# An S5 state walk re-split between VectorE and GpSimd, with its powers in PSUM, and one modulation row moved

## The chip, the cores and the metric

The kernel runs on the 8 cores of one Trainium2 chip. The time is device time in microseconds (us) of the slowest core; lower is better. The engines are named PE (TensorE), DVE (VectorE), ACT (ScalarE), POOL (GpSimd) and SP (SyncE, which issues most weight loads). PSUM is the memory that PE writes to, in banks of 512 fp32 columns; SBUF is the main on-chip memory.

## What is computed

One layer of a hybrid backbone, in fp32, on 512 latent tokens with 256 context tokens, model width 1024. The parts around the change are the S5 mixer (a complex diagonal recurrence, in both directions, 32 groups with 64 states each), the adaLN modulation and the long convolution:

```
mx = (silu(c) @ ada_w + ada_b).reshape(b, 6, 1, 1024)      # six modulation rows
hx = rmsnorm(x) * (1 + mx[:, 1]) + mx[:, 0];  zx = hx @ w_in
bu = einsum('gpn,blgn->blgp', b_bar, u);  bu[:, 0] += lam_bar * h0
h[t] = lam_bar * h[t - 1] + bu[t]                          # complex, by associative scan, two directions
y_x  = real(c_mat h_f) + real(c_mat h_b) reversed + d * u  # s5
s_x  = gelu(y_x) * sigmoid(gelu(y_x) @ w_glu)
e_x  = g2 * long_conv(g1 * long_conv(v))                   # hyena, by spectra
x = x + mx[:, 2] * (merge of attention, s_x, e_x with gates) @ w_out
x = x + mx[:, 5] * swiglu(rmsnorm(x) * (1 + mx[:, 4]) + mx[:, 3])
return rmsnorm(x, final_norm)
```

## The kernel before

Each core owns 64 of the 512 latent tokens and writes their output. The program is written by hand, engine by engine, with semaphores (`s[...]`, `ends`, `taken`, `bank_free`) between them; nothing is scheduled by a tool, so each engine's order is the order of its code.

**The S5 stage.** The 4 x 2 x 8 = 64 state groups that lie on the free axis (`NST`) are worked in four quarters of 16. For a quarter PE makes `BT`, `WT`, the chunk products `S` and the token products `Bu`; ACT copies the latter into `bu` (`tokens_in`). On DVE `block_sums(q)` (L1866) combines the chunk products with the powers 8, 16 and 32 of lambda into `Tsum` and counts `s["sums"]`. Then comes the walk, `own_states`, made of steps `advance(o, last, b, e)`: o = last x lambda^e + b, complex, as a product `z` with the real part, a product `w` with the imaginary part in two halves (real and imaginary parts swapped), the sum `z + w`, and the sum with `b`. A walk has one step with e = 64, one with 128, two with 256, seven chunk steps with e = 8 and eight token steps with e = 1. The token steps have 8 columns for each of 16 elements a quarter: 128 elements for one quarter, 384 for three. The others have 5, 3 or 1 columns.

DVE walks quarters 1 to 3 at once (`own_states(1)`, L1902), after its four block sums; GpSimd walks quarter 0 (`own_states(0)`, L2236), from `s["sums"]` = 1 on. Between its chunk and token steps GpSimd makes `u_lo`, the rounding remainder of the convolution's input `u_hi`, in two `low` operations. All powers are in SBUF (`lam[e]`). The walks end in `s["steps"]` (DVE) and `s["psteps"]` (GpSimd). PE waits for both before Y (L947), the product of states and c_mat:

```
gate(1, 0); branch(0, 0)
...
signal_spectra(0)       # waits for u_lo
ada(1, 0)
ada(2, 4)
...
pe.wait_ge(s["steps"], 1)
pe.wait_ge(s["psteps"], 1)
open_(1, "Y")
```

`ada(v, b)` is one modulation row on PE: the products of `silx` with four 1 MB chunks of `ada_w`; `ada_out(v, b)` on DVE takes it from PSUM.

**The convolutions** `CONVS` (it = 0 to 3) follow. Each has on PE `signal_spectra(it)` (with the filter taps of the next one beside it, which use `window[it + 1]`), in it = 0 and 2 a modulation row, `filter_spectrum(it + 1, j)`, and the inverse, which waits for GpSimd's `y_lo`. After them come the last branch, the output projection and the SwiGLU.

**The weight stream.** `plain` is a list of chunks in five SBUF slots; its order decides what SP loads when, and a chunk goes out when the one five places ahead of it (in the same slot) is used up. Around the change the order is ada_w columns 3 and 4, the GLU weights, window 0, the S5 branch, window 1, column 2, windows 2 and 3, column 5.

Of the kernel before, what the change touches and what calls it, by code (L numbers as in the profile page):

```python
# [89 lines left out]
def build(nc, a, out):  # L90
# [3 lines left out]
    with ctx:  # L94
# [137 lines left out]
        lam = {e: (r(f"lam{e}r", [P, NST]), r(f"lam{e}i", [P, NST])) for e in (1, 8, 16, 32, 64, 128, 256)}  # L232
# [278 lines left out]
        def _(pe):  # L511
# [425 lines left out]
            ada(2, 4)  # L937
# [67 lines left out]
            for it, (half_, o) in enumerate(CONVS):  # L1005
# [11 lines left out]
                if it in (0, 2):  # L1017
                    ada((0, 3)[it // 2], 5)
# [540 lines left out]
        def _(dve):  # L1559
# [390 lines left out]
            own_states(1)  # L1950
# [3 lines left out]
            ada_out(2, 4)  # L1954
# [101 lines left out]
            for it, (half_, o) in enumerate(CONVS):  # L2056
# [30 lines left out]
                if it in (0, 2):  # L2087
                    ada_out((0, 3)[it // 2], 5)
# [51 lines left out]
        def _(pool):  # L2140
# [95 lines left out]
            def own_states(q):  # L2236

                es = slice(16 * q, 16 * q + 16)

                def advance(o, last, b, e):  # L2240
                    n = last.shape[2] if len(last.shape) == 3 else 0
                    lr, li = (x[:, es].unsqueeze(2).to_broadcast([P, 16, n]) if n else x[:, es] for x in lam[e])
                    z, w = (x[:, 0:16 * n].rearrange("p (e c) -> p e c", c=n) if n else x[:, 0:16] for x in t5g)
                    halves = (slice(0, 8), slice(8, 16))
                    pool.drain()
                    pool.tensor_tensor(z, last, lr, ALU.mult)
                    for part in range(2):
# [220 lines left out]
```

## Time and profile before

| | us |
|---|---|
| median of 3 runs | 651.5 (648.87 to 652.53) |
| the profiled execution | 649.97 |
| its span (core 5, the slowest) | 648.2 |
| spans of cores 0 to 7 | 647.7, 645.3, 647.9, 648.0, 643.1, 648.2, 641.1, 647.7 |
| mean granted PE clock, core 0 / core 5 | 0.829 / 0.836 |
| PE busy | 508.6 (78%) |
| DVE busy | 336.6 (52%) |
| ACT busy | 189.3 (29%) |
| POOL busy | 171.3 (26%) |

Times in the trace count from the span's start on core 5 unless another core is named. A row of the timeline gives the start and length of an operation (xN: of N alike in a row), and in brackets how long the engine stood idle before it and who released it. PEclk is the granted PE clock, 1.00 being 2.4 GHz.

### The profile page before, as it was taken

Reading aid. Unit: us, or ns where it says so; the run is one execution under the profiler, and the core shown is the slowest. Engines: PE = TensorE matmul, PEld = TensorE weight load, DVE = VectorE, ACT = ScalarE, POOL = GpSimd, SP = SyncE. Lnnn points to the kernel's source line nnn. Section 1 sums busy time; section 2 is a strip of 40 time slices with the busy share of each in tenths; the row PEclk is TensorE's granted clock in tenths of the full one; section 3 lists DMA queues with packets and bytes.
Section 4 is the critical chain, followed back from the end, with each engine's and each line's share of the span. In section 5 each row is a group of like instructions: output and inputs, shape, how many; then the busy total and the mean of one; then the engine's idle time right before and its main releaser. Section 6 shows DMA issues by size and latency. Waiting matters only on the chain.

```text
span 648.2 us, 7775 instructions; the slowest of 8 cores (641.1 to 648.2 us)
## 1 busy us (share of the span) xinstructions
PE 508.6 (78%) x2693; PEld 323.8 (50%) x2693; DVE 336.6 (52%) x616; ACT 189.3 (29%) x276; POOL 171.3 (26%) x244
## 2 busy tenths in 40 slices
PE   1763999787997947977889688789589596699894
PEld 1612877676565413476534374368575463233331
DVE  1689661545275344349899833884848762200101
ACT  3346223323352444255660021231131312100200
POOL 0019880000000880067685011231302320000000
PEclk9985999967999867979978757688669779788777
DMA  8999139201740410222888935090211999999992
GB/s 244 342 327 304 44 67 127 65 2 38 211 131 0 143 65 1 65 83 56 266 244 296 336 112 213 13 318 1 65 66 50 310 315 341 346 334 337 327 354 75
DMA packets 39298, 113.96 MB, mean 176 GB/s; under 512 B 2329, under 2 KB 13209, under 8 KB 35676
## 3 DMA queue, kind: packets, MB, share of 16 engines
q1 hardware_dynamic: 35168, 102.64, 49.1%
q10 hardware_dynamic: 4092, 10.83, 6.9%
q8 instruction: 21, 0.34, 0.2%
q14 instruction: 17, 0.14, 0.1%
HBM read 111.63 MB, written 0.26 MB: 173 GB/s over the span
## 4 chain that ended last, share of the span: by engine, by line
PE 48%; DVE 32%; DMA 6%; issue 5%; ACT 4%; SPq 2%; DVEq 1%; POOL 1%; ACTq 1%; POOLq 0%
PE PS L563 16%; DVE tmp L1579 6%; PE PS L556 6%; DMA first_plain<-in_ada_w 5%; PE PS L557 5%; PE PS L558 5%; DVE sz L1579 4%; DVE tw L1579 2%; PE PS L977 2%; PE PS L699 2%; DVE sw L1579 1%; DVE sw L1919 1%; PE PS L783 1%; PE PS L980 1%; DVE sd L1579 1%
## 5 line engine op out<-in xcount | busy, mean ns | idle before, releaser
L2143 POOL TENSOR_TENSOR y_lo<-tw,y_hi 128x1024 fp32r<-128x1024 f32 x8 | 19.3, 2414 | 104.7 <-ACT y_hi L1156 104.7
L563 PE MATMUL PS<-late_plain,mT 128*64 128x512 f32 (+1 forms) x184 | 44.5, 650 | 1.7 <-ACTq L1528 1.7
L563 PE MATMUL PS<-plain,silx 128*64 128x512 f32 x128 | 36.3, 729 | 3.7 <-DMA plain<-in_ada_w 2.7
L556 PE MATMUL PS<-h_hi,whi 128*128 128x512 f32 x80 | 33.2, 415 | 6.6 <-DVE wlo L1582 6.6
L1582 DVE TENSOR_TENSOR wlo<-raw,whi 128x1024 fp32r<-128x1024 f32 (+1 forms) x14 | 19.0, 1360 | 31.6 <-ACT whi L1149 30.7
L557 PE MATMUL PS<-h_lo,whi 128*128 128x512 f32 x80 | 32.2, 403 | 0.0
L558 PE MATMUL PS<-h_hi,wlo 128*128 128x512 f32 x80 | 32.1, 401 | 0.0
L2214 POOL MEMSET cbd<- 128x2048 f32 x1 | 1.8, 1804 | 113.0 <-ACTq L1152 113.0
L2143 POOL TENSOR_TENSOR y_lo<-tmp,y_hi 128x512 fp32r<-128x512 f32 x16 | 20.4, 1277 | 41.9 <-ACT y_hi L1156 41.9
L563 PEld LDWEIGHTS PS<-late_plain,mT 128*64 128x64 f32 x184 | 14.4, 155 | 30.6 <-issue 28.3
L1579 DVE TENSOR_TENSOR gF<-PS,gF 128x512 f32<-128x512 f32 (+1 forms) x3 | 1.9, 647 | 49.4 <-PE PS L563 48.9
L1579 DVE TENSOR_TENSOR tmp<-PS,Gs 128x512 f32<-128x512 f32 (+1 forms) x36 | 23.8, 660 | 6.7 <-PE PS L558 2.3
L556 PE MATMUL PS<-y_hi,fw_hi 128*128 128x256 f32 x64 | 20.8, 324 | 8.1 <-POOL y_lo L2143 8.1
L556 PE MATMUL PS<-whi,h_hi 128*128 128x512 f32 x32 | 13.9, 433 | 14.4 <-issue 13.0
L1149 ACT ACTIVATE whi<-raw 128x1024 fp32r<-128x1024 f32 (+1 forms) x14 | 14.2, 1015 | 34.6 <-DMA raw<-in_w_in 31.8
L1579 DVE TENSOR_TENSOR tw<-PS,plain 128x512 f32<-128x512 f32 x16 | 11.1, 692 | 25.0 <-PE PS L980 24.3
L563 PEld LDWEIGHTS PS<-plain,silx 128*64 128x64 f32 x128 | 10.6, 161 | 26.8 <-issue 21.3
L1156 ACT ACTIVATE y_hi<-tmp 128x512 fp32r<-128x512 f32 x16 | 10.1, 632 | 44.8 <-DVE tmp L1579 25.6
L599 PE MATMUL PS<-ones,sqc 128*128 128x1 f32 x56 | 12.3, 353 | 13.4 <-DVE sqc L1579 13.4
L1156 ACT ACTIVATE y_hi<-tw 128x1024 fp32r<-128x1024 f32 x8 | 8.5, 1059 | 46.3 <-DVEq L1997 46.2
L1579 DVE TENSOR_TENSOR tmp<-tmp 128x256 f32<-128x256 f32 (+1 forms) x38 | 20.1, 529 | 2.9
L563 PE MATMUL PS<-plain,ho 128*64 128x512 f32 x96 | 21.5, 600 | 0.0
(415 smaller groups left out, 1328.1 us busy)
## 6 DMA issues: line engine op xcount, KB each, us to landing
plain<-in_ada_w SPq DMA_DIRECT2D x21, 1024.0 KB, 11.1
plain<-in_w_in SPq DMA_DIRECT2D x15, 1024.0 KB, 16.8
late_plain<-in_ffn_w_gu SPq DMA_DIRECT2D x13, 1024.0 KB, 22.6
raw<-in_w_in SPq DMA_DIRECT2D x12, 512.0 KB, 6.2
late_plain<-in_ffn_w_down SPq DMA_DIRECT2D x6, 1024.0 KB, 23.8
plain<-in_ffn_w_down SPq DMA_DIRECT2D x5, 1024.0 KB, 23.2
late_plain<-in_ffn_w_gu SPq DMA_DIRECT2D x6, 768.0 KB, 25.1
plain<-in_window SPq DMA_DIRECT2D x4, 1024.0 KB, 10.5
```

Of the source, the lines that this page charges most:

```text
L556: pe.matmul(o, w[0], x[0], start=first, stop=False)
L557: pe.matmul(o, w[0], x[1], start=False, stop=False)
L558: return pe.matmul(o, w[1], x[0], start=False, stop=last)
L563: ins = pe.matmul(PS[half(hf), 512 * b:512 * b + n], x, w[hf], start=first, stop=last)
L599: ins = pe.matmul(bank(0, 1, (KT + 1) * i + t), sqc[i % 2][:, 0, t0:t0 + P], ones[:, 0:1], start=True, stop=True)
L699: ins = pe.matmul(bank(b, 2 * NCH, 2 * NCH * j), uch2[:, 2 * i + j].rearrange("c s m -> c (s m)"), const("ORDER", NCH), start=True, stop=True)
L977: pe.matmul(bank(5, HC), x[:, f0:f0 + P], w[0], start=True, stop=(t > 0))
L1149: after().activation(whi[i][:, 0:kt * n], raw[i][:, 0:kt * n], ACT.Copy).then_inc(s_hi, 1)
L1156: return after().activation(o, i, ACT.Copy)
L1579: return after().tensor_tensor(o, x, y, op)
L1582: return after().tensor_tensor(o, x, hi_.bitcast(F32), ALU.subtract)
L2143: return pool.tensor_tensor(o, x, y, op)
```

## The change

1. The powers of lambda get one tile, `lamw`. ACT copies ten of its rows (powers 1, 8, 64, 128, 256; quarters 2 and 3; 128 x 320 elements) into PSUM bank 4, between `tokens_in(3)` and the `u_hi` copies. DVE's walk reads its powers there, and writes `w` and `z + w` to PSUM bank 5. So each of its VectorE operations has at most one input in SBUF. In the single-column steps `w` is one operation (a reversed view of the halves) instead of two.
2. DVE walks quarters 2 and 3, GpSimd quarters 0 and 1 in one pass, from `s["sums"]` = 2 on, with twice the elements in each operation.
3. The two `u_lo` operations go from GpSimd to DVE, in front of its chunk steps.
4. The modulation row `ada(2)` (column 4) goes from the place before Y to the second convolution (it = 1), and so does its `ada_out`. Column 4 moves in the weight stream from behind column 3 to behind window 2.

```diff
@@ the powers
-        lam = {e: (r(f"lam{e}r", [P, NST]), r(f"lam{e}i", [P, NST])) for e in (1, 8, 16, 32, 64, 128, 256)}
+        lamw = r("lamw", [P, 14, NST])
+        lam = {e: (lamw[:, 2 * i], lamw[:, 2 * i + 1]) for i, e in enumerate((1, 8, 64, 128, 256, 16, 32))}
@@ the weight stream
-        for v in (3, 4):
-            add_pairs(a["ada_w"], KD, v * D)
+        add_pairs(a["ada_w"], KD, 3 * D)
...
-            if it in (1, 3):
-                add_pairs(a["ada_w"], KD, (2, 5)[it // 2] * D)
+            if it:
+                add_pairs(a["ada_w"], KD, (0, 2, 4, 5)[it] * D)
@@ PE
             ada(1, 0)
-            ada(2, 4)
...
-                if it in (0, 2):
-                    ada((0, 3)[it // 2], 5)
+                if it < 3:
+                    ada((0, 2, 3)[it], 5)
@@ ACT
             tokens_in(3)
+            act.wait_ge(s["lam"], 1)
+            wait(act, taken["S", 3, 0, 0])
+            copy(bank(4, 10 * 32).rearrange("p (t x) -> p t x", t=10), lamw[:, 0:10, 32:NST])
+            act.drain().then_inc(s["lam"], 1)
@@ DVE, own_states
+                powers = bank(4, 10 * 16 * nq).rearrange("p (e r x) -> p e r x", e=5, r=2)
...
-                    lr, li = (x[:, es].unsqueeze(2).to_broadcast([P, 16 * nq, n]) if n else x[:, es] for x in lam[e])
-                    z, w = (x[:, 0:16 * nq * n].rearrange("p (e c) -> p e c", c=n) if n else x[:, 0:16 * nq] for x in (sz, sw))
+                    lr, li = (powers[:, (1, 8, 64, 128, 256).index(e), x] for x in range(2))
+                    z, w = sz[:, 0:16 * nq * max(n, 1)], bank(5, 16 * nq * max(n, 1))
...
+                        ins = dve.tensor_tensor(halves(w), halves(last)[:, :, ::-1], halves(li), ALU.mult)
                     link(ins)
-                    link(tt(z, z, w, ALU.add))
-                    link(tt(o, z, b, ALU.add))
+                    link(tt(w, z, w, ALU.add))
+                    link(tt(o, w, b, ALU.add))
...
+                dve.wait_ge(s["lam"], 2)
...
                 advance(H[:, es, 0], hsum[:, es], T_[:, :, 2], 256)
+                for i in range(2):
+                    dve.wait_ge(s["uh0"], i + 1)
+                    low(u_lo[i][:, :, :], vtok[:, :, i * HC:(i + 1) * HC], u_hi[i][:, :, :]).then_inc(s["ul0"], 1)
@@ DVE, caller
-            own_states(1)
+            own_states(2)
             branch_out(0, 0)
...
             ada_out(1, 0)
-            ada_out(2, 4)
@@ GpSimd, own_states
-                pool.wait_ge(s["sums"], q + 1)
+                pool.wait_ge(s["sums"], nq)
...
-                for i in range(2):
-                    pool.wait_ge(s["uh0"], i + 1)
-                    low(u_lo[i][:, :, :], vtok[:, :, i * HC:(i + 1) * HC], u_hi[i][:, :, :]).then_inc(s["ul0"], 1)
-                pool.wait_ge(s["bu"], q + 1)
+                pool.wait_ge(s["bu"], nq)
...
-            own_states(0)
+            own_states(2)
             pool.drain().then_inc(s["psteps"], 1)
```

How the orders stand. GpSimd before, at the end of the chunk steps (`H` the chunk states, `t5g` its two work tiles, `bu` the tokens):

```order
L2246 TENSOR_TENSOR t5g_135<-H,lam8r 128x16
L2248 TENSOR_TENSOR t5g_136<-H,lam8i 128x8 x2
L2250 TENSOR_TENSOR t5g_135<-t5g_135,t5g_136 128x16
L2252 TENSOR_TENSOR H<-t5g_135,So 128x16
L2143 TENSOR_TENSOR u_lo_191<-vtok,u_hi_190 128x1024
L2143 TENSOR_TENSOR u_lo_193<-vtok,u_hi_192 128x1024
L2246 TENSOR_TENSOR t5g_135<-H,lam1r 128x128
L2248 TENSOR_TENSOR t5g_136<-H,lam1i 128x64 x2
L2250 TENSOR_TENSOR t5g_135<-t5g_135,t5g_136 128x128
L2252 TENSOR_TENSOR bu<-t5g_135,bu 128x128
```

GpSimd now, at the same place:

```order
L2263 TENSOR_TENSOR t5g_122<-H,lamw 128x32
L2269 TENSOR_TENSOR t5g_123<-H,lamw 128x32
L2271 TENSOR_TENSOR t5g_122<-t5g_122,t5g_123 128x32
L2273 TENSOR_TENSOR H<-t5g_122,So 128x32
L2263 TENSOR_TENSOR t5g_122<-H,lamw 128x256
L2266 TENSOR_TENSOR t5g_123<-H,lamw 128x2x64 x2
L2271 TENSOR_TENSOR t5g_122<-t5g_122,t5g_123 128x256
L2273 TENSOR_TENSOR bu<-t5g_122,bu 128x256
```

The `u_lo` rows are gone, each row has twice the elements, and the single-column product is one row instead of a pair.

DVE now, from the last 256 step to the first chunk step (`PS` is PSUM, `sz` the product z):

```order
L1582 TENSOR_TENSOR sz<-hsum,PS 128x32
L1931 TENSOR_TENSOR PS<-hsum,PS 128x32
L1582 TENSOR_TENSOR PS<-sz,PS 128x32
L1582 TENSOR_TENSOR H<-PS,Tsum 128x32
L1585 TENSOR_TENSOR u_lo_178<-vtok,u_hi_177 128x1024
L1585 TENSOR_TENSOR u_lo_180<-vtok,u_hi_179 128x1024
L1582 TENSOR_TENSOR sz<-H,PS 128x32
L1931 TENSOR_TENSOR PS<-H,PS 128x32
L1582 TENSOR_TENSOR PS<-sz,PS 128x32
L1582 TENSOR_TENSOR H<-PS,So 128x32
```

Before, DVE has here the last 256 step and the first chunk step in a row, with a pair for `w` and all names in SBUF:

```order
L1579 TENSOR_TENSOR sz<-hsum,lam256r 128x48
L1919 TENSOR_TENSOR sw<-hsum,lam256i 128x3x8 x2
L1579 TENSOR_TENSOR sz<-sz,sw 128x48
L1579 TENSOR_TENSOR H<-sz,Tsum 128x48
L1579 TENSOR_TENSOR sz<-H,lam8r 128x48
L1919 TENSOR_TENSOR sw<-H,lam8i 128x3x8 x2
L1579 TENSOR_TENSOR sz<-sz,sw 128x48
L1579 TENSOR_TENSOR H<-sz,So 128x48
```

The `u_lo` rows stand between the steps now, the pair is one row, and w and z + w are in PSUM.

PE before, ahead of Y (a modulation row is four `silx` lines, one for each weight chunk):

```order
L558 MATMUL PS<-u_hi_190,fw_lo 128x256
L563 MATMUL PS<-plain_77,silx 64x512 x4
L563 MATMUL PS<-plain_73,silx 64x512 x4
L563 MATMUL PS<-plain_74,silx 64x512 x4
L563 MATMUL PS<-plain_75,silx 64x512 x4
L563 MATMUL PS<-plain_76,silx 64x512 x4
L563 MATMUL PS<-plain_77,silx 64x512 x4
L563 MATMUL PS<-plain_73,silx 64x512 x4
L563 MATMUL PS<-plain_74,silx 64x512 x4
L947 MATMUL PS<-bu,cbd 32x64 x64
```

PE now, at the same place, and behind it in the second convolution, between the signal spectra (`u_hi`) and the filter spectra (`y_hi`):

```order
L558 MATMUL PS<-u_hi_177,fw_lo 128x256
L563 MATMUL PS<-plain_77,silx 64x512 x4
L563 MATMUL PS<-plain_73,silx 64x512 x4
L563 MATMUL PS<-plain_74,silx 64x512 x4
L563 MATMUL PS<-plain_75,silx 64x512 x4
L946 MATMUL PS<-bu,cbd 32x64 x64
```

```order
L556 MATMUL PS<-u_hi_179,fw_hi 128x256
L557 MATMUL PS<-u_lo_180,fw_hi 128x256
L558 MATMUL PS<-u_hi_179,fw_lo 128x256
L563 MATMUL PS<-plain_76,silx 64x512 x4
L563 MATMUL PS<-plain_77,silx 64x512 x4
L563 MATMUL PS<-plain_73,silx 64x512 x4
L563 MATMUL PS<-plain_74,silx 64x512 x4
L556 MATMUL PS<-y_hi_184,fw_hi 128x256
L557 MATMUL PS<-y_lo_185,fw_hi 128x256
L558 MATMUL PS<-y_hi_184,fw_lo 128x256
```

Four of the eight `silx` lines ahead of Y now stand between the two spectra of the second convolution.

## Rows read from the trace of the kernel before

**Rows 1.** The page's chain that ended last, shares of the span by engine.
```profile
PE 48%; DVE 32%; DMA 6%; issue 5%; ACT 4%; SPq 2%; DVEq 1%; POOL 1%; ACTq 1%; POOLq 0%
```

**Rows 2.** Timeline of PE: start, length, engine, line, out<-in, count [idle before <-releaser].
```profile
344.43 12.83 PE L563 MATMUL PS<-plain,silx 128*64 128x512 f32 x48
...
362.28 3.57 PE L563 MATMUL PS<-plain,silx 128*64 128x512 f32 x8 [2.49 <-DMA plain<-in_ada_w]
...
366.58 3.77 PE L947 MATMUL PS<-bu,cbd 128*32 128x64 f32 x128 [0.73 <-DVEq L1935]
```

**Rows 3.** Timeline of DVE and POOL, last two block sums and the stretch before.
```profile
292.04 1.59 POOL L2143 TENSOR_TENSOR t5g<-lpi,bbi 128x512 f32<-128x512 f32 x1
...
292.74 0.95 DVE L1579 TENSOR_TENSOR sz<-sz,PS 128x768 f32<-128x768 f32 x1
...
308.67 0.43 DVE L1896 TENSOR_TENSOR sw<-sz,lam32i 128x96 f32<-128x96 f32 x2
...
309.60 0.36 DVE L1579 TENSOR_TENSOR Tsum<-sw,sz 128x192 f32<-128x192 f32 x1
...
325.43 2.52 POOL L2143 TENSOR_TENSOR u_lo<-vtok,u_hi 128x1024 fp32r<-128x1024 f32 x1 [3.32 <-ACT u_hi L1156]
...
325.75 2.42 DVE L1579 TENSOR_TENSOR sw<-sz,lam32r 128x192 f32<-128x192 f32 x1
...
328.09 2.57 DVE L1896 TENSOR_TENSOR sw<-sz,lam32i 128x96 f32<-128x96 f32 x2
```

**Rows 4.** Timeline of DVE, its walk of three quarters.
```profile
331.67 0.53 DVE L1579 TENSOR_TENSOR sz<-Tsum,lam64r 128x240 f32<-128x240 f32 x1
...
354.95 0.56 DVE L1579 TENSOR_TENSOR sz<-bu,lam1r 128x384 f32<-128x384 f32 x1
...
357.26 0.56 DVE L1579 TENSOR_TENSOR sz<-bu,lam1r 128x384 f32<-128x384 f32 x1
...
365.92 0.56 DVE L1579 TENSOR_TENSOR bu<-sz,bu 128x384 f32<-128x384 f32 x1
```

**Rows 5.** Timeline of POOL, operations of 512 elements, then its walk of one quarter.
```profile
211.71 1.06 POOL L2143 TENSOR_TENSOR t5g<-lpr,bbr 128x512 f32<-128x512 f32 x1 [0.26 <-issue]
...
214.11 1.26 POOL L2143 TENSOR_TENSOR pmr<-t5g,t5g 128x512 f32<-128x512 f32 x1
...
301.47 0.33 POOL L2246 TENSOR_TENSOR t5g<-Tsum,lam64r 128x80 f32<-128x80 f32 x1 [2.15 <-DVEq L1900]
...
335.83 0.41 POOL L2246 TENSOR_TENSOR t5g<-bu,lam1r 128x128 f32<-128x128 f32 x1
...
337.61 0.46 POOL L2252 TENSOR_TENSOR bu<-t5g,bu 128x128 f32<-128x128 f32 x1
...
338.21 0.48 POOL L2246 TENSOR_TENSOR t5g<-bu,lam1r 128x128 f32<-128x128 f32 x1
...
350.93 0.66 POOL L2252 TENSOR_TENSOR bu<-t5g,bu 128x128 f32<-128x128 f32 x1
```

**Rows 6.** Timeline of PE on core 0, Y.
```profile
361.90 3.78 PE L947 MATMUL PS<-bu,cbd 128*32 128x64 f32 x128 [4.23 <-DVEq L1935]
```

**Rows 7.** Timeline of the first to third convolutions, core 5.
```profile
415.57 10.52 PE L563 MATMUL PS<-plain,silx 128*64 128x512 f32 x32 [0.97 <-issue]
...
456.58 0.37 SPq L2321 DMA_DIRECT2D plain<-in_ada_w  x1
...
460.25 0.58 PE L556 MATMUL PS<-y_hi,fw_hi 128*128 128x256 f32 x1 [6.05 <-POOL y_lo L2143]
...
472.69 0.58 PE L556 MATMUL PS<-y_hi,iv_hi 128*128 128x256 f32 x1 [4.02 <-POOL y_lo L2143]
...
483.52 0.69 DVE L1579 TENSOR_TENSOR tw<-PS,plain 128x512 f32<-128x512 f32 x1 [3.90 <-PE PS L980]
```

**Rows 8.** Window: stretch, length, busy PE, PEld, DVE, ACT, POOL, PEclk, DMA share, GB/s.
```profile
454.00:460.00 6.00, 0.19 (x2) 0.00 (x0) 5.48 (x7) 1.06 (x1) 2.15 (x1) 0.71 0.38 107
```

**Rows 9.** The page's DMA issues: count, size, median us from issue to landing.
```profile
plain<-in_window SPq DMA_DIRECT2D x4, 1024.0 KB, 10.5
```

More of the change, by code:

```diff
@@ L1906, in own_states @@
                 es = slice(16 * q0, NST)
+                powers = bank(4, 10 * 16 * nq).rearrange("p (e r x) -> p e r x", e=5, r=2)
                 def advance(o, last, b, e):
                     n = last.shape[2] if len(last.shape) == 3 else 0
-                    lr, li = (x[:, es].unsqueeze(2).to_broadcast([P, 16 * nq, n]) if n else x[:, es] for x in lam[e])
-                    z, w = (x[:, 0:16 * nq * n].rearrange("p (e c) -> p e c", c=n) if n else x[:, 0:16 * nq] for x in (sz, sw))
+                    lr, li = (powers[:, (1, 8, 64, 128, 256).index(e), x] for x in range(2))
+                    z, w = sz[:, 0:16 * nq * max(n, 1)], bank(5, 16 * nq * max(n, 1))
+                    if n:
+                        lr, li = (x.unsqueeze(2).to_broadcast([P, 16 * nq, n]) for x in (lr, li))
+                        z, w = (x.rearrange("p (e c) -> p e c", c=n) for x in (z, w))
                     def halves(x):
@@ L1917, in advance @@
                     tt(z, last, lr, ALU.mult)
-                    for part in range(2):
-                        ins = dve.tensor_tensor(halves(w)[:, :, part], halves(last)[:, :, 1 - part], halves(li)[:, :, part],
-                                                ALU.mult)
+                    if n:
+                        for part in range(2):
+                            ins = dve.tensor_tensor(halves(w)[:, :, part], halves(last)[:, :, 1 - part], halves(li)[:, :, part],
+                                                    ALU.mult)
+                    else:
+                        ins = dve.tensor_tensor(halves(w), halves(last)[:, :, ::-1], halves(li), ALU.mult)
                     link(ins)
-                    link(tt(z, z, w, ALU.add))
-                    link(tt(o, z, b, ALU.add))
+                    link(tt(w, z, w, ALU.add))
+                    link(tt(o, w, b, ALU.add))
                 T_ = Tsum[:, es, :]
+                dve.wait_ge(s["lam"], 2)
                 advance(T_[:, :, 1:6], T_[:, :, 6:11], T_[:, :, 1:6], 64)
@@ L2086, in _ @@
                         filter_phase(it + 1, j)
-                if it in (0, 2):
-                    ada_out((0, 3)[it // 2], 5)
+                if it < 3:
+                    ada_out((0, 2, 3)[it], 5)
                 if it in (1, 2):
@@ L2234, in low, with own_states, halves @@
                 return product(o, x, hi_.bitcast(F32), ALU.subtract)
-            def own_states(q):
-                es = slice(16 * q, 16 * q + 16)
+            def own_states(nq):
+                es = slice(0, 16 * nq)
                 def advance(o, last, b, e):
                     n = last.shape[2] if len(last.shape) == 3 else 0
-                    lr, li = (x[:, es].unsqueeze(2).to_broadcast([P, 16, n]) if n else x[:, es] for x in lam[e])
-                    z, w = (x[:, 0:16 * n].rearrange("p (e c) -> p e c", c=n) if n else x[:, 0:16] for x in t5g)
-                    halves = (slice(0, 8), slice(8, 16))
+                    lr, li = (x[:, es].unsqueeze(2).to_broadcast([P, 16 * nq, n]) if n else x[:, es] for x in lam[e])
+                    z, w = (x[:, 0:16 * nq * n].rearrange("p (e c) -> p e c", c=n) if n else x[:, 0:16 * nq] for x in t5g)
+                    def halves(x):
+                        return x.rearrange("p (q x e) c -> p q x e c" if n else "p (q x e) -> p q x e", q=nq, x=2)
                     pool.drain()
                     pool.tensor_tensor(z, last, lr, ALU.mult)
-                    for part in range(2):
-                        pool.tensor_tensor(w[:, halves[part]], last[:, halves[1 - part]], li[:, halves[part]], ALU.mult)
+                    if n:
+                        for part in range(2):
+                            pool.tensor_tensor(halves(w)[:, :, part], halves(last)[:, :, 1 - part], halves(li)[:, :, part],
+                                               ALU.mult)
+                    else:
+                        pool.tensor_tensor(halves(w), halves(last)[:, :, ::-1], halves(li), ALU.mult)
                     pool.drain()
```

## The prediction, made before the change was run

> **What bounds the kernel now.** I read the chain of work that ended last [rows 1]: TensorE (PE) carries 48% and VectorE (DVE) 32%, GpSimd (POOL) 1%. So the end is set by PE and DVE in turns, and the question is which of them holds the stage that the change touches. The timeline of PE there [rows 2] shows Y (L947) starting at 366.58, released by DVE's walk. Just ahead of it PE works off two modulation rows, the second of which ends at 362.28 + 3.57 = 365.85. The two are nearly tied: taking work from one engine alone would bring 0.7 us.
>
> The timelines of DVE and GpSimd side by side [rows 3] show a second thing. A DVE operation with both inputs in SBUF is stretched while GpSimd works: a 128x192 operation takes 0.36 us at 309.60 and 2.42 us at 325.75, beside GpSimd's 128x1024 subtraction (`u_lo`, from 325.43), and the pair behind it takes 2.57 where the pair at 308.67 takes 0.43. An operation with one input in PSUM is not: at 292.74 it takes 0.95 us beside a 1.59 us GpSimd operation, exactly as without one.
>
> **DVE's walk, the cost of its parts.** DVE's own operations [rows 4]: 128x192 elements 0.36 us, 128x384 0.56 us. That is 0.16 us + 1.04 ns an element. A token step of three quarters has four passes over 384 elements and repeats every 357.26 − 354.95 = 2.31 us. The walk begins at 331.67 and ends at 365.92 + 0.56 = 366.48, 34.8 us; with each operation at its unstretched time I get 29.7, so about 5.1 us of it are contention. The `u_lo` stall in the last block sum costs (2.42 − 0.36) + (2.57 − 0.43) = 4.2 us.
>
> After the change DVE's last block sum ends 4.2 us sooner, and the walk starts at 331.67 − 4.2 = 327.5. Then come two quarters; a step over n elements costs 2.31 us − 4 × (384 − n) × 1.04 ns. A token step (256) is 1.78 us, eight are 14.2. The steps with 64 (160 elements) and 128 (96) cost 1.38 + 1.11; the nine single-column steps (32) 0.85 each, less some 0.06 for one product in place of two halves, 7.0 together. The two `u_lo` subtractions that DVE takes over are 1024 elements each, 1.27 us by the same line, together 2.5. The sum is 26.2: **DVE ends at 353.7, 12.8 us sooner.** Of these, 9.3 are contention and 6.0 elements, less the 2.5.
>
> This takes operations with a PSUM operand as no dearer than the others, which [rows 3] bear out for one input at 768 elements (0.95, as by the line: 0.16 + 0.80) but no row shows for a result in PSUM beside it. The bounds: nothing, or the fixed 0.16 us a second time for each of the walk's 86 operations (10 in the 64 and 128 steps, 9 × 4, 8 × 5), 13.8 us, DVE at 367.5. I take nothing, since it is the nearest row; up to 72 ns an operation (6.2 us) would stay inside what follows. The Trainium skill bears on this: "VectorE: DVE Perf Modes", section on the TRN2 errata, gives a fixed 120 cycles from PSUM against 58 from SBUF at 0.96 GHz; by it, an estimate of 65 ns more an operation and 5.6 us in all, DVE would end at 359.3, just inside GpSimd's end, and the forecast would stand. The row at 292.74 does not show that extra.
>
> **GpSimd's walk.** It takes two quarters in one pass, so it starts when the second block sum is done (309.96, the end of the operation at 309.60 [rows 3]) and not after the first: at 310.2 where it was 301.47 [rows 5], so 8.7 us later. Its way to the last chunk step was 301.47 to 322.11 (325.43 less the 3.32 it then waited), 20.6 us. Doubled, the steps with few elements hardly change; the 64 and 128 steps (80 and 48 elements more in four passes, by the prices below) grow by about 1.0. Against that DVE's SBUF pairs stop at 327.5, worth some 0.7. I take 310.2 + 20.6 + 1.0 − 0.7 = 331.1. The two `u_lo` (the first 2.52 us [rows 3]) are gone from its queue.
>
> A token step is what matters. At 128 elements it repeats every 338.21 − 335.83 = 2.38 us. Rows for more elements exist: product 128x512 1.06 us against 128x128 0.41, so 1.69 ns an element; sum 1.26 against 0.46, 2.1 ns. 128 more elements in four passes are 128 × 2 × (1.69 + 2.1) = 0.97 us, so 3.35 us a step and 26.8 for eight. DVE's two `u_lo`, with both inputs in SBUF, hold it up by up to their length; I add 2.0. **GpSimd ends at 359.9**, and with the semaphore Y starts near 360.2, 6.4 us sooner. GpSimd becomes the bound of this stage, with DVE 6.3 us ahead of it. Ends for this term: with no delay by DVE 358, and with a step of 4.76 us (time in proportion to elements) 371.5.
>
> A rule of the skill speaks against the move itself: "GPSIMD Engine Reference", section 4.1 on engine selection, would keep elementwise work on VectorE, as GpSimd is about half as fast with two inputs. The rows agree (2.1 ns an element against 1.04).
>
> **PE ahead of Y.** Without its second row (32 matmuls) PE ends `ada(1)` at 344.43 + 32 × 0.267 = 353.0. ScalarE's copy of the powers, 128x320, sits ahead of `u_hi` and so ahead of the gates; 320 elements are 0.5 us by DVE's line; ScalarE has a line of its own, so I take 0.6, all of it on PE's way to the gates: 353.6. That leaves PE 6.6 us ahead of GpSimd. DVE waits neither for the copy nor for `u_hi`: in before both `u_hi` copies are there when GpSimd starts at 325.43 and soon after, and DVE wants them at 331.6. `u_lo` is ready on DVE by 332.9; PE wants the first at 338.4, cover 5.5 us; without it the rest would lie on PE, which still has its 6.6.
>
> **Y itself.** 3.77 us on core 5; core 0, whose PE had been idle for 4.23 us before it, needs 3.78 [rows 6]. So the 6.6 us of idle time that now stand ahead of Y cost Y nothing.
>
> **The moved row.** In the second convolution PE idles 6.05 us before 460.25 and 4.02 before 472.69, both times for GpSimd's `y_lo` [rows 7]; a row of 32 matmuls costs 8.55 us (as `ada(1)`) or, at a lower clock, 10.52 (at 415.57). Placed behind the signal spectra it starts at 460.25 − 6.05 = 454.2 and ends at 462.8 to 464.7. The filter spectra behind it occupy 472.69 − 4.02 − 460.25 = 8.4 us, so they end at 471.2 to 473.1, where 472.69 is the time of need. Cost 0 to 0.4 us; 8.6 if the cover were gone. DVE's two additions for it are 2 × 0.7 us at most by its line, in the time in which PE waits for `y_lo`. The memory is quiet there (DMA share 0.38, 107 GB/s [rows 8]), so its four 1 MB chunks have room; they go out as the first convolution's row frees their slots, by 426.1, and are wanted at 454. But they go through SP's queue ahead of window 3, which now waits for window 2's slot, released where SP issues the last column at 456.58 in before. A window takes 10.5 us from issue to landing [rows 9], so window 3 lands by 475 even with another transfer beside it, and is used from 483.52: hidden by 8 us. `load_filter(1)` on ScalarE waits for GpSimd's walk, 351.6 now and 360 then, and its weights are wanted in the first convolution's second half at the earliest, behind 415.57: hidden.
>
> **Sum.** −6.4 for Y, 0 to +0.4 for the moved row, 0 for the rest: 649.97 − 6.4 = 643.6 for an execution like the profiled one. The median of the runs is 1.5 above it, so I forecast **645.0 us**.
>
> **Rivals.**
> *A, forecast (0.52):* GpSimd bound, −4 to −9: 640.5 to 647.5.
> *B, given back later (0.20):* Core 0 had Y at 361.90 [rows 6], 4.7 us before core 5, and its span is only 0.5 shorter (647.7 against 648.2). Its mean granted clock was lower too, 0.829 against 0.836. If what is won ahead of Y comes back in the same way, −6.4 becomes −2 to 0: 649 to 651.5. Against it: the clock explains most of that, and nothing in the change lowers it.
> *C, GpSimd hardly slower per step (0.10):* then PE and DVE set Y at 354, −12.5: 651.5 − 12.5 = 639. The row at 512 elements speaks against.
> *D, PSUM results dear (0.06):* at 0.16 us an operation DVE ends at 367.5, +1.0: 651.5 + 1.0 = 652.5; at 0.13, 364.9 and 649.9. No row shows such a cost, and none excludes it for results.
> *E, slower (0.12):* GpSimd in proportion to elements, 331.1 + 8 × 4.76 + 2 = 371.2, +4.7: 651.5 + 4.7 = 656.2. The point that decides is a step of (366.4 − 333.1) / 8 = 4.16 us; the last sum of its walk in [rows 5] (0.66 us against 0.46) shows that its operations do stretch when it is disturbed. Against it: from 327.5 on DVE has few operations with two SBUF inputs left.
>
> **Chances.** A change of 0.5% (3.3 us) is what this kernel's measurement can tell from none: faster is below 648.2, slower above 654.8. Faster: A whole, C, a quarter of B and little of D, 0.68. Same: the rest of B, D and a sixth of E, 0.22. Slower: 0.10. The range 640.0 to 651.5 holds A, B and half of D; C and E stay out.
>
> **What would show it.** In the profile after: Y near 360, released by the GpSimd walk's semaphore; DVE idle from about 354; DVE operations of the walk with equal durations beside GpSimd's; a GpSimd token step near 3.35 us; PE idle some 6 us before Y; in the second convolution the two idle times nearly gone, with the inverse no later after Y than before. Wrong if GpSimd's step is above 4.16 us, if DVE's PSUM operations are longer than 0.16 us + 1.04 ns an element, if PE waits for window 3, or if cores even out in the tail.

## The result, and the profile after

The changed kernel takes 640.6 us (median of 4 runs, 640.0 to 644.0) against 651.5 (648.9 to 652.5): a ratio of 0.985, 95% interval 0.982 to 0.988. By the ratio 9.6 us are saved, by the two medians 10.9. Ratios are taken over fast runs alone, as in some executions, whatever the kernel, the cores of one die show a lower granted clock and take some per cent longer. It was timed against before twice more, on other occasions: 0.990 (0.987 to 0.994) and 0.989 (0.987 to 0.991). The forecast was 645.0 in 640.0 to 651.5.

The page's chain, which answers to [rows 1], is still led by PE and DVE. GpSimd's share stays at 1%, although it sets Y now, since the profile puts no name to PE's wait there:

```profile
PE 49%; DVE 30%; issue 6%; DMA 5%; ACT 5%; SPq 2%; DVEq 1%; POOL 1%; ACTq 1%; POOLq 0%
```

The timeline of PE ahead of Y, core 5, answers to [rows 2]. One modulation row is left, PE is done with it at 345.7, and then stands idle for 8.28 us:

```profile
338.61 7.09 PE L563 MATMUL PS<-plain,silx 128*64 128x512 f32 x32
...
353.97 3.79 PE L946 MATMUL PS<-bu,cbd 128*32 128x64 f32 x128 [8.28 <-issue]
```

GpSimd's timeline, the same core, answers to [rows 5]: its walk's first operation, the first products of token steps 1, 2, 3, 4 and 5, and its last sum:

```profile
305.83 0.47 POOL L2263 TENSOR_TENSOR t5g<-Tsum,lamw 128x160 f32<-128x160 f32 x1 [10.16 <-DVEq L1903]
...
326.16 0.63 POOL L2263 TENSOR_TENSOR t5g<-H,lamw 128x256 f32<-128x256 f32 x1
...
330.20 1.43 POOL L2263 TENSOR_TENSOR t5g<-bu,lamw 128x256 f32<-128x256 f32 x1
...
334.25 0.64 POOL L2263 TENSOR_TENSOR t5g<-bu,lamw 128x256 f32<-128x256 f32 x1
...
337.52 0.63 POOL L2263 TENSOR_TENSOR t5g<-bu,lamw 128x256 f32<-128x256 f32 x1
...
340.76 0.63 POOL L2263 TENSOR_TENSOR t5g<-bu,lamw 128x256 f32<-128x256 f32 x1
...
353.10 0.72 POOL L2273 TENSOR_TENSOR bu<-t5g,bu 128x256 f32<-128x256 f32 x1
```

It is done at 353.82, 0.15 us before Y starts: GpSimd is the bound of the stage (experiment 4 tests it). A token step takes 340.76 − 337.52 = 3.24 us, the first two 4.04 and 4.05. And VectorE, which answers to [rows 4] (the end of the second block sum, the walk's first operation, `u_lo`, a single-column sum, then operations of the token steps):

```profile
305.26 0.36 DVE L1582 TENSOR_TENSOR Tsum<-sw,sz 128x192 f32<-128x192 f32 x1
...
323.54 0.32 DVE L1582 TENSOR_TENSOR sz<-Tsum,PS 128x160 f32<-128x160 f32 x1
...
327.69 3.44 DVE L1585 TENSOR_TENSOR u_lo<-vtok,u_hi 128x1024 fp32r<-128x1024 f32 x2
...
331.61 0.20 DVE L1582 TENSOR_TENSOR PS<-sz,PS 128x32 f32<-128x32 f32 x1
...
339.02 0.42 DVE L1582 TENSOR_TENSOR sz<-bu,PS 128x256 f32<-128x256 f32 x1
...
339.88 0.43 DVE L1582 TENSOR_TENSOR PS<-sz,PS 128x256 f32<-128x256 f32 x1
...
340.80 0.42 DVE L1582 TENSOR_TENSOR sz<-bu,PS 128x256 f32<-128x256 f32 x1
...
351.02 0.42 DVE L1582 TENSOR_TENSOR bu<-PS,bu 128x256 f32<-128x256 f32 x1
```

A sum with an input and its result in PSUM takes 0.43 us for 256 elements and 0.20 for 32, beside a busy GpSimd. A token step takes 340.80 − 339.02 = 1.78 us. VectorE is done at 351.44, 2.4 us before GpSimd.

**A yardstick.** The stage begins for both walks with the second block sum; its end on core 5 is 309.96 in before and 305.62 now. That difference arises ahead of the change, and over the eight cores it is nil: the mean is 307.5 in before and 307.4 after. So I measure each engine's end from the end of the second block sum on the same core, and take the mean over the eight cores of the profiled execution:

| us after the second block sum | before | after |
|---|---|---|
| fourth block sum done | 21.2 | 17.9 |
| PE's work ahead of Y done | 54.7 | 41.8 |
| VectorE's walk done | 56.7 | 45.8 |
| GpSimd's walk done | 41.5 | 48.3 |
| Y starts | 56.8 | 48.5 |
| from Y to the end of the core's span | 281.9 | 281.4 |

Y starts 8.3 us sooner (on single cores the value is 56.6 to 57.0 before, 48.3 to 49.2 after), and the rest of the program is as long as before. These 8.3 us lie within what the three timings say (6.3 to 9.6).

The moved row, in the second convolution, answers to [rows 7]: the row itself, the issue of window 3, the inverse, the first use of window 3.

```profile
440.68 7.09 PE L563 MATMUL PS<-plain,silx 128*64 128x512 f32 x32
...
443.66 0.37 SPq L2339 DMA_DIRECT2D plain<-in_window  x1
...
459.71 0.58 PE L556 MATMUL PS<-y_hi,iv_hi 128*128 128x256 f32 x1 [5.99 <-POOL y_lo L2157]
...
469.11 0.69 DVE L1582 TENSOR_TENSOR tw<-PS,plain 128x512 f32<-128x512 f32 x1 [2.41 <-PE PS L979]
```

The inverse starts 459.71 − 353.97 = 105.7 us after Y, where it was 472.69 − 366.58 = 106.1.

### The profile page after: what moved, and what is told of

It reads as the page before. It is cut to its first block, busy times and chain, and to the rows that moved or that the text cites. A ratio compares the mean times of both kernels' runs of the same rounds, so it can differ in the third digit from the quotient of the medians.

```text
span 638.9 us, 7761 instructions; the slowest of 8 cores (634.5 to 638.9 us)
## 1 busy us (share of the span) xinstructions
PE 493.3 (77%) x2693; PEld 312.7 (49%) x2693; DVE 323.6 (51%) x609; ACT 189.4 (30%) x277; POOL 172.9 (27%) x233
## 4 chain that ended last, share of the span: by engine, by line
PE 49%; DVE 30%; issue 6%; DMA 5%; ACT 5%; SPq 2%; DVEq 1%; POOL 1%; ACTq 1%; POOLq 0%
PE PS L563 16%; DVE tmp L1582 7%; PE PS L556 6%; PE PS L557 5%; PE PS L558 5%; DMA first_plain<-in_ada_w 5%; DVE sz L1582 3%; DVE tw L1582 3%; PE PS L976 2%; DVE sd L1582 2%; PE PS L699 1%; PE PS L783 1%; DVE sw L1582 1%; SPq L2339 1%; PE PS L815 1%
## 5 line engine op out<-in xcount | busy, mean ns | idle before, releaser
L563 PE MATMUL PS<-late_plain,mT 128*64 128x512 f32 (+1 forms) x184 | 46.1, 669 | 1.7 <-ACTq L1531 1.7
L563 PE MATMUL PS<-plain,silx 128*64 128x512 f32 x128 | 30.3, 628 | 1.0 <-issue 1.0
L1155 ACT ACTIVATE y_hi<-tmp 128x512 fp32r<-128x512 f32 x16 | 10.1, 631 | 45.3 <-DVE tmp L1582 26.2
L1582 DVE TENSOR_TENSOR tmp<-tmp 128x256 f32<-128x256 f32 (+1 forms) x38 | 20.3, 535 | 2.9
L556 PEld LDWEIGHTS PS<-h_hi,whi 128*128 128x128 f32 x80 | 14.9, 187 | 10.9 <-DVE wlo L1585 7.4
L556 PE MATMUL PS<-y_hi,fw_hi 128*128 128x256 f32 x64 | 18.8, 294 | 1.3 <-POOL y_lo L2157 1.3
```

The costliest lines, as they stand in the source:

```text
L556: pe.matmul(o, w[0], x[0], start=first, stop=False)
L563: ins = pe.matmul(PS[half(hf), 512 * b:512 * b + n], x, w[hf], start=first, stop=last)
L1155: return after().activation(o, i, ACT.Copy)
L1582: return after().tensor_tensor(o, x, y, op)
```

## The experiments

Each was run beside the kernel before; "Y" is always the mean over eight cores of its start after the second block sum, 56.8 in before and 48.5 in the changed kernel (48.4 in both later executions of it).

**1. The moved row alone**, put into the kernel before:

```diff
             ada(1, 0)
-            ada(2, 4)
```

> The kernel before with part 4 alone: the modulation row of column 4 is worked in the second convolution, the walks are untouched. Theory (the two-engine tie): Y is still held by VectorE's walk, so it starts at most 0.7 us sooner, PE idles about 8 us ahead of it, and the time is that of before within 0.5% (650.8 to 651.5 us). Rival (the row was the bound): the row's 8.6 us come off, 643 us.

Measured: ratio 0.999 (0.997 to 1.001), Y at 56.6. PE on core 2 has the row gone, and waits nearly twice as long as I had expected, since the row had also kept it waiting for its weights:

```profile
342.22 7.61 PE L562 MATMUL PS<-plain,silx 128*64 128x512 f32 x32
...
365.32 3.78 PE L945 MATMUL PS<-bu,cbd 128*32 128x64 f32 x128 [15.49 <-DVEq L1933]
```

The row was not the bound. In the second convolution the inverse starts 105.6 us after Y on the mean, against 105.8 in before and 105.5 in the changed kernel: moving it costs nothing there.

**2. Powers and w back in SBUF**, in the changed kernel:

```diff
-                    lr, li = (powers[:, (1, 8, 64, 128, 256).index(e), x] for x in range(2))
-                    z, w = sz[:, 0:16 * nq * max(n, 1)], bank(5, 16 * nq * max(n, 1))
+                    lr, li = (x[:, es] for x in lam[e])
+                    z, w = sz[:, 0:16 * nq * max(n, 1)], sw[:, 0:16 * nq * max(n, 1)]
```

> The changed kernel with the powers and w in SBUF again, all else as changed (ScalarE still copies the powers, and nobody reads them). Theory (contention): VectorE operations with two SBUF inputs and GpSimd's hold each other up, as the 5.1 us of stretching in before; both walks are at work together for 28 us, so Y starts 2 to 5 us later than in the changed kernel, 643 to 646 us, and VectorE's token step is longer than 1.78 us. Rival (PSUM does nothing, the gain is the new split): Y as in the changed kernel, 640.6 us, VectorE's step 1.78 us.

Measured: ratio 1.002 (1.000 to 1.004). Y at 57.8, 9.3 us later than in the changed kernel, about twice my upper bound of 5: without PSUM the whole gain is gone, new split and all. Core 3, the first products of two token steps of each engine while both are at work, a sum of VectorE, and the same of VectorE when GpSimd is done:

```profile
353.94 0.63 POOL L2263 TENSOR_TENSOR t5g<-bu,lamw 128x256 f32<-128x256 f32 x1
...
354.11 0.73 DVE L1582 TENSOR_TENSOR sz<-bu,lamw 128x256 f32<-128x256 f32 x1
...
355.71 0.96 DVE L1582 TENSOR_TENSOR sw<-sz,sw 128x256 f32<-128x256 f32 x1
...
357.39 0.63 POOL L2263 TENSOR_TENSOR t5g<-bu,lamw 128x256 f32<-128x256 f32 x1
...
357.57 0.74 DVE L1582 TENSOR_TENSOR sz<-bu,lamw 128x256 f32<-128x256 f32 x1
...
362.81 0.42 DVE L1582 TENSOR_TENSOR sz<-bu,lamw 128x256 f32<-128x256 f32 x1
...
363.68 0.42 DVE L1582 TENSOR_TENSOR sw<-sz,sw 128x256 f32<-128x256 f32 x1
...
364.59 0.43 DVE L1582 TENSOR_TENSOR sz<-bu,lamw 128x256 f32<-128x256 f32 x1
```

Beside GpSimd VectorE's token step takes 357.57 − 354.11 = 3.46 us, alone 364.59 − 362.81 = 1.78; the sum of 256 elements 0.96 against 0.42. GpSimd's step takes 3.45 there, 3.24 in the changed kernel. So nearly all of the loss is VectorE's: 94% in a step, against 7% for GpSimd.

**3. The old split, with VectorE making `u_lo`:**

```diff
-            own_states(2)      # VectorE
+            own_states(1)
-            own_states(2)      # GpSimd
+            own_states(1)
```

> The changed kernel with the old split: VectorE walks quarters 1 to 3 with its powers in PSUM (480 columns copied) and makes u_lo, GpSimd walks quarter 0 alone. Theory: VectorE starts at 323.5 as in the changed kernel and needs 29.7 us unstretched plus 3.4 for u_lo, so it ends at 356.6 and Y starts 2.6 us later than in the changed kernel: about 643 us. Of the 8.4 us at Y, 5 to 6 then come without the new split. Rival (the split carries the gain): Y 6 us or more later, 647 us or above.

Measured: ratio 0.992 (0.990 to 0.994), Y at 51.3, 2.8 us later than in the changed kernel, with VectorE's end at 51.2. The rival is refuted: 56.8 − 51.3 = 5.5 of the 8.3 us at Y come without the new split.

**4. `u_lo` on GpSimd again**, with the new split (the loop with the two `low` operations goes back between GpSimd's chunk and token steps):

> The changed kernel with both u_lo operations back on GpSimd, between its chunk and token steps. Theory (GpSimd is the bound of the stage now): its walk grows by 2 x 2.5 us and loses the 1.8 us that VectorE's u_lo cost it, so Y starts 3.4 us later than in the changed kernel, 644 us, and VectorE's walk ends about 3.4 us sooner without being held up while GpSimd makes u_lo. Rival (VectorE is the bound): Y starts sooner by up to 2.4 us or at the same time, 638 to 640.6 us.

Measured: ratio 0.994 (0.992 to 0.996). Y at 52.3, 3.8 us later, with GpSimd done at 52.1; VectorE done at 42.2, 3.6 sooner. GpSimd is the bound, as the theory has it.

**5. Powers in PSUM, w in SBUF:**

```diff
-                    z, w = sz[:, 0:16 * nq * max(n, 1)], bank(5, 16 * nq * max(n, 1))
+                    z, w = sz[:, 0:16 * nq * max(n, 1)], sw[:, 0:16 * nq * max(n, 1)]
```

> The changed kernel with w back in SBUF and only the powers in PSUM: the two products of a step keep one SBUF input, the two sums have two again. Theory (only operations with two SBUF inputs are held up, and by GpSimd's share of the time): about half of the 11.9 us that all of them cost come back, VectorE ends 5 to 6 us later than in the changed kernel, Y starts 3 to 4 us later: 642.5 to 644.5 us. Rival (one SBUF input or two makes no difference once the powers are away): Y as in the changed kernel, at most +0.3 us.

Measured: ratio 0.994 (0.991 to 0.997); VectorE done at 51.2, 5.3 us later, Y at 51.3, 2.9 us later than in the changed kernel of the same comparison (ratio 0.990). On core 7 a step shows which operations pay: the product with a power in PSUM takes 0.42, the two sums with both inputs in SBUF 0.62 and 0.83.

```profile
341.95 0.42 DVE L1582 TENSOR_TENSOR sz<-bu,PS 128x256 f32<-128x256 f32 x1
...
342.80 0.62 DVE L1582 TENSOR_TENSOR sw<-sz,sw 128x256 f32<-128x256 f32 x1
...
343.45 0.83 DVE L1582 TENSOR_TENSOR bu<-sw,bu 128x256 f32<-128x256 f32 x1
```

**6. The row back ahead of Y**, in the changed kernel. All eight banks are taken at that point (one by the first row, one by Y, four by the signal spectra, one by the powers, one by w), so a bank had to be freed:

```diff
-            copy(bank(4, 10 * 32)..., lamw[:, 0:10, 32:NST])
+            copy(bank(5, 512)[:, 256:384]..., lamw[:, 0:4, 32:NST])
...
+                    lr, li = (powers[...]) if e < 64 else (x[:, es] for x in lam[e])
...
             ada(1, 0)
+            ada(2, 4)
```

> The changed kernel with the modulation row of column 4 back ahead of Y (stream order of before). Its PSUM bank is made free by keeping only the powers 1 and 8 in PSUM, beside w in bank 5; the four steps with 64, 128 and 256 read their powers in SBUF. Theory (PE becomes the bound of the stage once the walks are short): PE is done with one row 41.8 us after the second block sum and with two no sooner than 50.4, against 48.5 for Y in the changed kernel, and more if the weight chunks keep it waiting as in before: Y 2 to 6 us later, 641 to 645 us. Rival (the 8 us of idle PE hold the row): Y at most 0.5 us later and the second convolution shorter, 640 us or below.

Measured: ratio 0.998 (0.994 to 1.001), Y at 55.6, 7.2 us later than in the changed kernel beside it (8), a little more than my upper bound of 6. The walks are not the reason: VectorE is done at 46.0 and GpSimd at 48.5 (45.9 and 48.3 in 8), so the four steps that read their powers in SBUF again cost nothing at Y. PE on core 2:

```profile
356.99 2.33 PE L564 MATMUL PS<-plain,silx 128*64 128x512 f32 x8 [1.06 <-DMA plain<-in_ada_w]
...
362.12 3.18 PE L564 MATMUL PS<-plain,silx 128*64 128x512 f32 x8 [2.79 <-DMA plain<-in_ada_w]
...
365.22 3.78 PE L948 MATMUL PS<-bu,cbd 128*32 128x64 f32 x128
```

Y follows the row without a gap. The row costs its own time and two waits for weights (1.06 and 2.79 us). So the move, which alone is worth nothing, is what lets the shorter walks count.

**7. `u_lo`'s input from PSUM.** ScalarE copies the input into four banks that are free just then, so VectorE's `u_lo` has one SBUF input:

```diff
-                    low(u_lo[i][:, :, :], vtok[:, :, i * HC:(i + 1) * HC], u_hi[i][:, :, :])
+                    low(u_lo[i][:, :, :], PS[:, 1024 + 2048 * i:2048 + 2048 * i].rearrange(...),
+                        u_hi[i][:, :, :])
```

> The changed kernel, and ScalarE also copies the input of u_lo into four free PSUM banks, so that VectorE's two u_lo operations have one SBUF input. Theory: GpSimd is no longer held up at its first two token steps (2 x 0.8 us) and ends 1.6 us sooner, VectorE 0.9 sooner; Y starts 1.6 us sooner, the time 1 to 2 us below the changed kernel in the same comparison. PE gets its gates 2.2 us later, with 8 us to spare. Rival (GpSimd's own operations are long there for another reason): GpSimd's end unchanged, no gain, or the later gates cost.

Measured: ratio 0.991 (0.987 to 0.994), no better than the changed kernel beside it. GpSimd was done at 46.6 on every core, 1.7 us sooner than in 8, as expected. In the profiled execution cores 4 to 7 had a mean granted clock of only 0.80 to 0.81, so only cores 0 to 3 (0.86 to 0.90) can be compared with the other profiles: Y at 46.8 on three of them (47.5 on the mean of all eight), and at 47.7 on core 0, where PE was the last. On cores 4 to 7 PE was the last too, with Y at 47.8 to 48.1; how much of that is their clock this execution does not tell. The later gates were expected and came: PE began its gate products 26.0 us after the second block sum on the mean, 23.9 in 8. On core 6 it waited 4.55 us for its gates, behind ScalarE's added copies, and ended at 348.41 + 8.63 = 357.04:

```profile
335.17 6.69 PE L563 MATMUL PS<-plain,bT 128*64 128x512 f32 x16 [4.55 <-ACT gates L1253]
...
348.41 8.63 PE L563 MATMUL PS<-plain,silx 128*64 128x512 f32 x32
```

**8. The changed kernel again**, in the same comparison:

> The changed kernel itself, on the same chip as the three others, so that they can be compared with it. Ratio to before 0.985 as measured first; Y 48.5 us after the second block sum on every core.

Measured: ratio 0.990 (0.987 to 0.994), not the 0.985 of the first timing, and Y at 48.3 to 48.7, 48.4 on the mean.

**9. As 7, with the gates ahead of a conversion on ScalarE:**

```diff
-            table(iv_lo, iv_in[1], "iv", "part3")
             gate_out(1, 0)
+            table(iv_lo, iv_in[1], "iv", "part3")
```

> The kernel with u_lo's input in PSUM, and ScalarE's conversion of iv_lo (1.9 us) moved behind the gates, so that PE gets its gates sooner. Theory (with u_lo from PSUM, PE took over as the bound of the stage on the cores where it ran at the lower clock, at 47.7 to 48.2 us after the second block sum against GpSimd's 46.6): PE ends 1.9 us sooner, GpSimd is the bound again on every core, Y 46.7 us after the second block sum, 1.7 us sooner than in the changed kernel; time 1.7 us below it (0.27%). Rival (PE's lateness is its clock, not the gates): Y at 47.5 still.

Measured: ratio 0.987 (0.985 to 0.989), Y at 46.8 on seven cores and 47.1 on the eighth, 1.6 us sooner than in the changed kernel; PE was done at 42.0 to 47.0. PE began its gate products at 24.0, 2.1 us sooner than in 7, and was done 3.2 us sooner on the mean (43.8 against 47.0). The mean granted clock was higher than on cores 4 to 7 of 7's profile (0.83 to 0.87), so the earlier gates account for 2.1 of the 3.2 us; that the clock makes the rest is argued, not shown. Core 3, VectorE's two `u_lo` and GpSimd's operations beside them:

```profile
328.43 2.55 DVE L1590 TENSOR_TENSOR u_lo<-PS,u_hi 128x1024 fp32r<-128x1024 f32 x2
...
329.28 0.72 POOL L2279 TENSOR_TENSOR bu<-t5g,bu 128x256 f32<-128x256 f32 x1
...
330.14 0.63 POOL L2269 TENSOR_TENSOR t5g<-bu,lamw 128x256 f32<-128x256 f32 x1
...
333.38 0.63 POOL L2269 TENSOR_TENSOR t5g<-bu,lamw 128x256 f32<-128x256 f32 x1
```

The two `u_lo` take 2.55 us instead of 3.44, and GpSimd's token step beside them 333.38 − 330.14 = 3.24 instead of 4.05.

**10. The changed kernel a third time**, beside 9:

> The changed kernel itself beside it on the same chip, for the comparison. Y 48.4 us after the second block sum; ratio to before 0.985 to 0.990.

Measured: ratio 0.989 (0.987 to 0.991), Y at 48.4. The timing does not separate 9 from it (641.0 and 641.6 us); the 1.6 us at Y rest on the profiles.

**11. Operands in PSUM and the moved row, nothing else** (3 and 4 together: old split, `u_lo` on GpSimd):

> The kernel before with part 1 (operands in PSUM) and the moved row alone: VectorE walks quarters 1 to 3, GpSimd quarter 0 and makes u_lo. Theory (contention, and nothing else, is what PSUM takes away): the last block sum is still held up 4.2 us by GpSimd's u_lo, as its operands stay in SBUF, and the walk takes 29.7 us and not 34.8; so VectorE ends 21.2 + 29.7 = 50.9 us after the second block sum, 5.8 sooner than in before, and Y follows at 51: about 645 us, as with u_lo on VectorE. Rival (part of PSUM's gain in the changed kernel came by the smaller walk): Y 54 us after the second block sum or later.

Measured: ratio 0.988 (0.983 to 0.992), and Y at 47.5 to 47.8 on six of the eight cores, sooner than in the changed kernel, and sooner than I had expected; 49.6 and 51.9 on cores 0 and 6. The 4.2 us that I had added for `u_lo` beside the last block sum fell away on most cores. On core 6 `u_lo` meets the block sum's last operation:

```profile
323.39 2.50 POOL L2154 TENSOR_TENSOR u_lo<-vtok,u_hi 128x1024 fp32r<-128x1024 f32 x1 [5.83 <-ACT u_hi L1155]
...
326.14 2.48 DVE L1582 TENSOR_TENSOR Tsum<-sw,sz 128x192 f32<-128x192 f32 x1
```

and on core 1 it has just missed it:

```profile
322.89 0.36 DVE L1582 TENSOR_TENSOR Tsum<-sw,sz 128x192 f32<-128x192 f32 x1
...
323.69 2.38 POOL L2154 TENSOR_TENSOR u_lo<-vtok,u_hi 128x1024 fp32r<-128x1024 f32 x1 [7.30 <-ACT u_hi L1155]
```

ScalarE's copy of the powers (0.57 us, ahead of `u_hi`) has moved `u_lo` to the edge of the block sum: it starts 16.3 to 18.0 us after the second block sum here, 15.5 to 17.3 in before. Whether they collide hangs on some tenths of a us: on core 0 it starts at 16.6 and costs 2 us, on core 2 at 17.1 and costs nothing. On the mean over all eight cores Y is at 48.5, as in the changed kernel.

**12. As 11, with the collision excluded:**

```diff
+                pool.wait_ge(s["sums"], 4)
                 for i in range(2):
                     pool.wait_ge(s["uh0"], i + 1)
```

> The kernel with the old split and the operands in PSUM, in which GpSimd now waits for the fourth block sum before it makes u_lo, so that no u_lo can fall beside a block sum. Theory (on six cores u_lo just missed the last block sum and VectorE ended 47.7 us after the second one; on cores 0 and 6 it hit its last operation, which cost 2 and 4 us): VectorE ends at 47.4 to 47.7 on all eight cores and Y follows, 0.8 us sooner than in the changed kernel; ratio to before 0.984 to 0.988. Rival (the two cores were late for another reason): they stay at 49.6 and 51.9.

Measured: 638.3 us, ratio 0.983 (0.981 to 0.985), just below what I had expected, and Y at 47.5 to 47.8 on all eight cores, 47.6 on the mean; the rival is refuted. Core 0: the ends of the second and fourth block sums, `u_lo`, a VectorE sum beside it with PSUM operands (240 elements, 0.41), and Y, released by VectorE:

```profile
308.25 0.36 DVE L1582 TENSOR_TENSOR Tsum<-sw,sz 128x192 f32<-128x192 f32 x1
...
325.51 0.36 DVE L1582 TENSOR_TENSOR Tsum<-sw,sz 128x192 f32<-128x192 f32 x1
...
326.09 2.38 POOL L2154 TENSOR_TENSOR u_lo<-vtok,u_hi 128x1024 fp32r<-128x1024 f32 x1 [6.71 <-ACT u_hi L1155]
...
326.83 0.41 DVE L1582 TENSOR_TENSOR PS<-sz,PS 128x240 f32<-128x240 f32 x1
...
356.13 3.79 PE L946 MATMUL PS<-bu,cbd 128*32 128x64 f32 x128 [4.26 <-DVEq L1947]
```

This is the fastest kernel of the study, faster than before for certain; against the changed kernel its lead at Y is 0.8 us, and the intervals of their ratios overlap in one of three timings.

## Why the prediction held, point by point

- **What bounds the stage**: two engines nearly tied, so that one edit alone brings nothing. Shown by 1 (row alone 0.999), by 2 and by 6 (all else without the one or the other 1.002 and 0.998).
- **Contention** takes a VectorE operation with two SBUF inputs and spares one with an input in PSUM: shown by 2 and 5, down to the single operation. Its size in before, 5.1 us in the walk, is confirmed by 11 and 12: the walk of three quarters ends on the mean 56.7 − 21.2 = 35.5 us after the fourth block sum in before and 47.5 − 17.3 = 30.2 us after it in 12, where 29.7 was worked out.
- **PSUM results at no price** (rival D): held, 0.43 us for 256 elements where 0.16 + 0.27 was assumed, and 0.20 for 32. A VectorE token step without contention takes 1.78 us either way, in PSUM (after) and in SBUF (2). The estimate of 65 ns an operation from the Trainium skill ("VectorE: DVE Perf Modes", the section on the TRN2 errata) does not show here.
- **VectorE's walk**: 27.9 us instead of 26.2 on core 5. Two terms were mis-sized. The larger is `u_lo`, 3.44 us instead of 2.5: I had counted what it does to GpSimd and not the reverse; 9 shows 2.55 without contention. The other are the nine single-column steps, for which I had taken 7.0 us: the two ahead of `u_lo` took 0.83 and 0.81, the seven behind it 0.86 each, 7.7 together, so one product in place of two halves did not bring the 0.06 us a step that I had counted. Neither had an effect on Y.
- **GpSimd's walk**, the bound: worked out as 49.9 us after the second block sum (359.9 − 309.96), measured 48.2 on core 5 (353.82 − 305.62). This is 1.7 of the 1.9 us between the forecast 6.4 and the measured 8.3. The way to the last chunk step took 20.3 us instead of 20.9, a token step 3.24 instead of 3.35 (eight: 0.9 less), the delay by `u_lo` 1.6 instead of 2.0. The prices of an element from rows at 128 and 512 were right to 3% (0.63 − 0.41 = 0.22 us for 128 more elements of a product, where 1.69 ns each make 0.22). What was too long is the step that they were added to: the 2.38 us of before were read beside VectorE operations with two SBUF inputs, and in 12, where VectorE has none in its walk, the same step of 128 elements takes 2.24 to 2.28 us on all eight cores. So contention was in the base of GpSimd's term too. Time in proportion to elements (rival E) and an element at nothing (C) are both refuted.
- **PE ahead of Y**: worked out to end 353.6 − 309.96 = 43.6 us after the second block sum on core 5, measured 345.70 − 305.62 = 40.1; idle 8.3 instead of 6.6 us. Y cost 3.79 after this idle time, as in before.
- **The moved row**: cost nothing, as forecast, but one detail missed. I wrote that both idle times of PE would nearly be gone. The first is; the second grew, from 4.02 to 5.99 us, because the row took 7.09 us and the filter spectra behind it 5.95, both at a granted clock of 1.00, where I had 8.55 to 10.52 and 8.4 (in before the same filter spectra ran at 0.64). PE then reached its wait for GpSimd's `y_lo` sooner. What sets the inverse is the chain through VectorE, ScalarE and GpSimd, in which VectorE works with hardly a gap from 448.88 to 457.52 while PE's filter spectra end at 453.72, and against Y that chain did not move. Window 3 was issued 443.66 − 353.97 = 89.7 us after Y (456.58 − 366.58 = 90.0 was expected) and was there in time.
- **Given back later** (rival B): not seen. From Y to the end takes 281.9 us before and 281.4 after; single executions of the same kernel differ by more (285.7 and 280.7 in the two others of the changed kernel).
- **The number**: 640.6 is 4.4 us below the forecast and only 0.6 above the lower end of the range; that it fell inside is partly luck. Of the 4.4 us, 1.9 are at Y, as above. Another 1.5 are what I had added because the median of before lay that much above its profiled execution; after the change the two are alike (640.62 and 640.73). The last 1.0 is within the scatter and has no cause shown.
- **Slips in the sums**: −9 from 651.5 is 642.5 and not 640.5, so by its own bounds rival A ends above the time measured. Rival B, from 649 on, has nothing below 648.2, so its quarter in "faster" had no ground. The `u_lo` of 1024 elements is 1.22 us by the line, not 1.27. None of them moves the forecast.

**What the prediction did not see.** It took the change for one thing of three parts. The experiments price them: with operands in PSUM and the row moved, Y comes at 47.6 with the old split and `u_lo` on GpSimd (12; 48.5 on the mean without 12's wait, 11), at 51.3 with the old split and `u_lo` on VectorE (3), at 52.3 with the new split and `u_lo` on GpSimd (4), and at 48.5 with the new split and `u_lo` on VectorE (the changed kernel). So the new split and the move of `u_lo`, on which half of the working was spent, bring nothing over it: `u_lo` on VectorE costs the old split 3.7 us (Y at 51.3 against 47.6) and the new split gets 2.8 of them back. The share of contention in VectorE's gain (9.3 of 12.8 us) was the number that said so, and I did not follow it to the question whether the other parts were still needed.

## What to carry to other kernels

When two engines share the SBUF and both are busy, look first at whether the slow one's partner has operations with two SBUF inputs, and put one operand of each in PSUM, before moving work between the engines. When two engines are tied for a stage, judge edits in pairs: here the row's move was worth 0.2 us at Y alone (1) and 7 us beside the shorter walks (6). And keep a long operation from starting at a time set by chance beside a short chain that it can hold up: a wait on work that is nearly done cost nothing here (12) and made every core alike.

## What the runs showed of the hardware

- Where both engines run chains of short operations and VectorE's have two SBUF inputs, VectorE bears nearly the whole loss: its token step went from 1.78 to 3.46 us, GpSimd's from 3.24 to 3.45 (2, core 3). Longer VectorE operations do hold GpSimd up: beside those of 192 and 384 elements in the last block sum GpSimd's operations of 32 elements took 0.43 to 0.58 us (after, core 5, 319.56 to 322.32), and 1024 elements cost it 0.8 us each (after), and nothing with one input in PSUM (9).
- A GpSimd operation of 256 elements took 0.63 us (product) and 0.73 (sum), of 32 elements 0.25 to 0.27; the gap to the next one that depends on it adds about 0.15.
